# The back rotation of a diagonal scan: both products and the angle subtraction on VectorE, GpSimd left with loads

**Trace summary.** How to read it: one execution, slowest core, us unless ns; L and a number is a source line. 1 busy time by engine, 2 the same in 40 slices (tenths; PEclk the granted TensorE clock), 3 DMA queues, 4 the chain that set the end, 5 groups by cost and what they waited for, 6 DMA issues and landing times.

```text
span 859.2 us, 12856 instructions; the slowest of 8 cores (852.7 to 859.2 us)
## 1 busy us (share of the span) xinstructions
PE 758.7 (88%) x4748; PEld 389.4 (45%) x4748; DVE 397.9 (46%) x556; ACT 265.4 (31%) x492; POOL 105.1 (12%) x108
## 2 busy tenths in 40 slices
PE   0257856899988699989999999999999999999996
PEld 0234423454544245545555555555555544444442
DVE  4897856999994278822112112212211212322232
ACT  4947526154415255421111111111111111111111
POOL 4021193142122000010000000000000000000000
PEclk9988969899998799999999999999999999999998
DMA  9830031020109677642332324242322042233221
GB/s 219 230 109 31 1 49 26 2 39 8 55 2 179 162 239 270 173 85 50 53 60 40 71 37 74 38 74 37 70 41 37 1 138 108 98 125 120 98 74 73
DMA packets 24251, 73.00 MB, mean 85 GB/s; under 512 B 2816, under 2 KB 3712, under 8 KB 24192
## 3 DMA queue, kind: packets, MB, share of 16 engines
q0 software_dynamic: 10368, 24.12, 16.9%
q1 hardware_dynamic: 13536, 47.38, 16.4%
q10 hardware_dynamic: 288, 0.69, 0.4%
HBM read 78.13 MB, written 18.17 MB: 112 GB/s over the span
## 4 chain that ended last, share of the span: by engine, by line
PE 74%; DVE 9%; issue 6%; DMA 5%; ACT 3%; POOL 3%; DVEq 0%; ACTq 0%; SPq 0%; POOLq 0%
PE PSUM L413 38%; PE PSUM L427 19%; PE PSUM L398 7%; PE PSUM L295 7%; DMA WOUT<-wout 3%; PE PSUM L275 1%; DMA XR<-x 1%; DVE S L873 1%; ACT JNK L478 1%; DVE XN L789 1%; POOL CLP L1158 1%; DVE S L861 1%; DVE S L878 1%; DVE CA L844 1%; PE PSUM L369 1%
## 5 line engine op out<-in xcount | busy, mean ns | idle before, releaser
L413 PE MATMUL PSUM<-XT,WGU 128*128 128x436 bf16 (+1 forms) x1760 | 325.6, 348 | 2.4 <-ACT SIL L730 2.4
L413 PEld LDWEIGHTS PSUM<-XT,WGU 128*128 128x128 bf16 x1760 | 172.3, 98 | 154.8 <-issue 4.5
L1086 DVE TENSOR_TENSOR ACT<-PSUM,SIL 128x436 bf16<-128x436 f32 (+1 forms) x110 | 67.1, 611 | 254.7 <-PE PSUM L413 253.1
L427 PE MATMUL PSUM<-WD,ACT 128*128 128x512 bf16 x748 | 161.6, 379 | 1.0 <-DVE ACT L1086 1.0
L295 PE MATMUL PSUM<-XT,WIN 128*128 128x436 bf16 (+1 forms) x640 | 129.5, 363 | 22.8 <-ACT XC L542 9.3
L730 ACT ACTIVATE SIL<-PSUM 128x436 f32<-128x436 f32 (+1 forms) x110 | 58.6, 534 | 260.7 <-PE PSUM L413 260.6
L427 PEld LDWEIGHTS PSUM<-WD,ACT 128*128 128x128 bf16 x748 | 73.1, 98 | 89.5 <-issue 1.4
L295 PEld LDWEIGHTS PSUM<-XT,WIN 128*128 128x128 bf16 x640 | 63.5, 102 | 85.9 <-issue 38.2
L275 PE MATMUL PSUM<-IDB,XN 128*128 128x128 bf16 x272 | 25.4, 249 | 52.8 <-DVE XN L789 47.9
L398 PE MATMUL PSUM<-WOUT,MIX 128*128 128x512 bf16 x272 | 63.8, 391 | 7.7 <-DMA WOUT<-wout 7.7
L1096 DVE TENSOR_TENSOR X1R<-PSUM,X1R 128x512 f32<-128x512 f32 x34 | 23.5, 691 | 84.1 <-PE PSUM L427 84.1
(11 more groups left out here) (143 smaller groups left out, 580.5 us busy)
## 6 DMA issues: line engine op xcount, KB each, us to landing
WGU<-wgu POOLq DMA_DIRECT2D x22, 512.0 KB, 6.3
XR<-x SPq DMA_DIRECT2D x17, 512.0 KB, 8.9
X<-x SPq DMA_DIRECT2D x17, 512.0 KB, 5.0
x_s<-X SPq DMA_DIRECT2D x17, 512.0 KB, 3.0
X1R<-x_s SPq DMA_DIRECT2D x17, 512.0 KB, 4.0
y<-YO SPq DMA_DIRECT2D x17, 512.0 KB, 2.9
WD<-wd POOLq DMA_DIRECT2D x22, 256.0 KB, 7.0
WIN<-win POOLq DMA_DIRECT2D x16, 256.0 KB, 7.4
```

Source lines behind the costliest of these rows:

```text
L413: mm = e.matmul(PSUM[:, b, 0:hi - lo], lhsT=WGU[f % 3][:, gi, k, :], rhs=XT[:, k, lo:hi], start=(k == 0), stop=(k == 7))
L427: mm = e.matmul(PSUM[:, b, :], lhsT=ACT_[f][:, t * 128:(t + 1) * 128], rhs=WD[f][:, half * 512:(half + 1) * 512], start=(f == 0), stop=(f ...
L1086: e.tensor_tensor(out=ACT_[f][:, lo:hi], in0=PSUM[:, b, 0:hi - lo], in1=SIL[(5 * f + q) % 2][:, 0:hi - lo], op=MUL).then_inc(ACV.sem, ACV. ...
```

**Timings so far.**

- median of 3 runs: 859.01 us (858.88 to 860.76)
- the profiled execution's own time: 860.97 us
- its span (slowest of 8 cores; all: 852.7 to 859.2): 859.2 us
- TensorE matmuls busy: 758.7 us, 88%
- VectorE busy: 397.9 us, 46%
- ScalarE busy: 265.4 us, 31%
- GpSimd busy: 105.1 us, 12%
- chain that ended last: TensorE, VectorE, issue, DMA, ScalarE, GpSimd: 74%, 9%, 6%, 5%, 3%, 3%

**Task.**

```python
def hybrid_layer(x, ...):
    xn = rms_norm(x, norm_mix)
    proj = xn @ w_in
    b_g, c_g, xc, u = jnp.split(proj, [W_CONV, 2 * W_CONV, 3 * W_CONV], axis=-1)
    conv_out, conv_new = short_conv_group(b_g, c_g, xc, conv_past, conv_w)   # b_g * conv3(c_g * xc)
    ssm_out, hr, hi = s5_group(u, ...)
    x = x + jnp.concatenate([conv_out, ssm_out], axis=-1) @ w_out
    hn = rms_norm(x, norm_ffn)
    return x + (jax.nn.silu(hn @ w_gate) * (hn @ w_up)) @ w_down, conv_new, hr, hi

def s5_group(u, ...):
    lam_bar = jnp.exp(lam * dt)
    bu = jnp.einsum('gph,blgh->blgp', b_bar, uf.astype(jnp.complex64))
    bu = bu.at[:, 0].add(lam_bar * h0)
    _, h = lax.associative_scan(_ssm_combine, (a, bu), axis=1)               # h_t = lam_bar h_{t-1} + bu_t
    y = jnp.einsum('ghp,blgp->blgh', c_mat, h).real + d_skip * uf
    z = jax.nn.gelu(y.reshape(bsz, L, W_SSM))
    gate = jax.nn.sigmoid(z @ w_glu.astype(f32) + b_glu.astype(f32))
    return (z * gate).astype(u.dtype), jnp.real(h_last), jnp.imag(h_last)
```

**Modification.** The sine product of the back rotation moves from GpSimd to VectorE, right behind the cosine product, and part 4 waits for it there. The subtraction of whole turns moves from GpSimd to VectorE: for groups 0 and 1 right behind their rounding in the preparation, for groups 2 and 3 behind part 4 of the first half of steps 1 and 2. GpSimd keeps, in the steps, only the loads it had between its products.

```diff
@@ scalar: angles, sines @@
                 if j >= 2:
-                    e.wait_ge(*LV(("cm", j - 2, 1)))
-                    e.wait_ge(*RTP((j - 2, 1)))
+                    e.wait_ge(*LV(("sm", j - 2, 1)))
...
-                e.wait_ge(*PP(("turn", j)))
+                e.wait_ge(*TBV(("t", j)))
@@ vector @@
+            def unturn(j):
+                e.wait_ge(*TBV(("r", j)))
+                e.tensor_tensor(out=t3(SIN[j % 2]), in0=t3(SIN[j % 2]), in1=t3(COS[j % 2]), op=SUB).then_inc(
+                    TBV.sem, TBV.up(("t", j)))
...
                 if part == 3:
                     e.wait_ge(*LV(("sc", j, hk)))
                     e.tensor_tensor(out=f4(S2), in0=f4(S1), in1=cb, op=MUL).then_inc(LV.sem, LV.up(("cm", j, hk)))
+                    e.tensor_tensor(out=f4(S3), in0=f4(S1), in1=sn, op=MUL).then_inc(LV.sem, LV.up(("sm", j, hk)))
                 if part == 4:
-                    e.wait_ge(*LV(("cm", j, hk)))
-                    e.wait_ge(*RTP((j, hk)))
+                    e.wait_ge(*LV(("sm", j, hk)))
...
             turn(0)
+            unturn(0)
             ub(4)
             tt(f4(CLR), f4(CLR), f4(CLP), SUB, "clr", "clp0")
...
             turn(1)
+            unturn(1)
             for q in range(5):
                 vx(0, q)
...
                 scan_part(i, 0, 4)
+                if 0 < i < 3:
+                    unturn(i + 1)
                 scan_part(i, 1, 0)
@@ gpsimd @@
-            def unturn(j):
-                e.wait_ge(*TBV(("r", j)))
-                e.tensor_tensor(out=t3(SIN[j % 2]), in0=t3(SIN[j % 2]), in1=t3(COS[j % 2]), op=SUB).then_inc(
-                    PP.sem, PP.up(("turn", j)))
-
-            def back(j, hk):
-                sn = SIN[j % 2][:, 2 * hk:2 * hk + 2, :].unsqueeze(1).to_broadcast([128, 2, 2, NCP])
-                e.wait_ge(*LV(("sc", j, hk)))
-                e.tensor_tensor(out=f4(S3), in0=f4(S1), in1=sn, op=MUL).then_inc(RTP.sem, RTP.up((j, hk)))
...
-            unturn(0)
             e.wait_ge(*PV("clr"))
             e.tensor_tensor(out=f4(CLP), in0=c4(O_CI), in1=l4(L9R), op=MUL).then_inc(PP.sem, PP.up("clp"))
...
-            unturn(1)
             for i in range(4):
-                back(i, 0)
-                if 0 < i < 3:
-                    unturn(i + 1)
                 for n in ((10, 11), (12, 13, 14), (15,), ())[i]:
                     load_win(n)
-                back(i, 1)
             e.wait_ge(*PJ((11, 4)))
             e.wait_ge(*PJ((7, 4)))
             for k in range(4):
                 e.dma_start(out=WGLU[:, k, :], in_=wglu_d[k]).then_inc(LDGLU.sem, LDGLU.up(k, 16))
             e.wait_ge(*ES("es"))
             for k in range(8):
                 e.dma_start(out=WOUT[k][:, :], in_=wout_d[k]).then_inc(LDWO.sem, LDWO.up(k, 16))
@@ sync @@
-            e.wait_ge(*LV(("cm", 2, 1)))
-            e.wait_ge(*RTP((2, 1)))
+            e.wait_ge(*LV(("sm", 2, 1)))
             load_x2(0)
             load_x2(1)
-            e.wait_ge(*LV(("cm", 3, 1)))
-            e.wait_ge(*RTP((3, 1)))
+            e.wait_ge(*LV(("sm", 3, 1)))
             load_x2(2)
             load_x2(3)
```

More of the change, by code:

```diff
@@ L224, in program @@
                              "acv", "y1v", "yov", "ktv", "tbv"))
-        PP, MKP, CHP, RTP = (sig(n) for n in ("pp", "mkp", "chp", "rtp"))
+        PP, MKP, CHP = (sig(n) for n in ("pp", "mkp", "chp"))
         BK = Banks()
```

**Outcome.** The edit hardly moved the run time (-0.49%).

The kernel after takes 854.98 us (median), beside 859.51 us for the kernel before in the same comparison: ratio 0.9951, 95% interval 0.9934 to 0.9969, so about 4.2 us or 0.5% faster.

The account below looks back on a forecast made before the run. VectorE and TensorE were taken to bound the kernel by turns up to the output projection. Loss ahead and gains in the steps made -1.9 us, with w_out about 4 us earlier: about -6 us, 853.2 us, range 849.0 to 857.5.

Parts of the forecast that it names:

- the larger part of the gain behind the steps: Before the output projection: gate weights begun some 28 us earlier on idle queues, so w_out lands about 4 us earlier.
- The gain in the steps: Steps over the groups: VectorE no longer waits for or contends with GpSimd's products; 4.2 us gained over the four steps.
- step 0: First step over the groups: no wait for GpSimd's sine product and a shorter cosine product with its partner, -2.0 us.
- steps 1 and 2: Middle steps: VectorE saves about 2 us each, but TensorE waited for it only 0.89 us, so -0.9 us each.
- step 3: Last step over the groups: forecast to give -0.4 us.
- The loss forecast ahead of the steps: Preparation ahead of the convolution products: the moved angle subtractions on VectorE cost +2.3 us net.
- the second angle subtraction: Behind the second angle reduction on VectorE: waits for GpSimd's 2.10 us copy, then takes about 1.2 us; +3.0 us.
- the first one: Angle subtraction for the first group: on VectorE it no longer stretches work on the chain, -0.7 us.

**Why the prediction was right, and which of its terms was too small.**

**The main cause is the earlier load of the gate weights.** The forecast put the larger part of the gain behind the steps: freed of its products, GpSimd would begin these loads 28 us earlier on idle queues, and w_out, which stands behind them, would land about 4 us earlier. That held. In the kernel before, the loads ran when the DMA engines were full. The table by stretch (time; busy time of TensorE, its weight loads, VectorE, ScalarE, GpSimd; granted TensorE clock; DMA share; GB/s), kernel before and then after:

```profile
225.00:258.00 33.00, 28.96 (x480) 15.78 (x468) 32.79 (x42) 7.63 (x15) 5.47 (x4) 0.99 0.07 29
258.00:292.00 34.00, 24.24 (x188) 11.92 (x188) 12.23 (x40) 16.41 (x29) 6.11 (x12) 0.85 0.97 204
```

```profile
225.00:258.00 33.00, 28.62 (x475) 15.64 (x464) 32.49 (x45) 7.62 (x15) 2.12 (x4) 0.98 0.16 31
258.00:292.00 34.00, 29.22 (x193) 13.73 (x194) 10.96 (x37) 16.20 (x29) 4.76 (x9) 0.86 0.95 197
```

From 225 to 258 us the DMA engines of the kernel before were 7% busy, and from there to the arrival of w_out 97%. After the change the 0.5 MB of gate weights moves in the idle stretch (16%), begun at 229.12 us instead of 257.17 us. w_out itself is begun 0.6 us behind the sample states in both kernels, but the last of its loads landed 25.3 us behind its issue instead of 28.6 us. The wait of TensorE for w_out fell from 7.7 to 3.6 us in the mean of the cores. Moving the four loads alone, with every product left on GpSimd, made the kernel 3.4 us faster (856.07 us), and the new arithmetic alone, with the loads held where they were, 0.9 us (858.31 us); the whole change makes 4.2 us.

**The gain in the steps was sized right in the sum, and by step partly by luck.** The forecast took 2.0 us off step 0, 0.9 us off steps 1 and 2 each, where TensorE had waited no longer than that, and 0.4 us off step 3: 4.2 us. Measured from the first product of step 0 to the end of the sample states, it is 4.0 us (124.2 to 120.3 us). By step, from VectorE's first product to the next step's, it is 1.9, 1.6 and 1.1 us gained in steps 0 to 2; step 3, to the end of the sample states, became 0.6 us longer. So step 0 came out as forecast, steps 1 and 2 gave 0.9 us more together, and step 3 took 1.0 us back. VectorE saved more in the middle steps, where even a 2-element instruction beside GpSimd's subtraction took 2.31 us in the kernel before and takes 0.17 us now:

```profile
176.30 2.75 POOL L1123 TENSOR_TENSOR SIN<-SIN,COS 128x1024 f32<-128x1024 f32 x1 [1.83 <-DVE COS L815]
176.76 2.31 DVE L892 TENSOR_TENSOR ZPO<-S,S 128x2 f32<-128x2 f32 x1
```

Part of that went into a new wait of VectorE for TensorE, 0.51 us where TensorE's projections had been waiting for VectorE, and part only put VectorE further ahead of TensorE: from TensorE's first output matmuls (L369) of step 3 to the end of the sample states the slowest cores took 22.1 us before and 22.0 us after.

**The loss forecast ahead of the steps was too small, and this is the term that was mis-sized.** The forecast had the second angle subtraction wait for GpSimd's copy and then run, +3.0 us, less 0.7 us for the first one, +2.3 us. From the first rounding to step 0 it measured +3.2 us. Both of the forecast's parts came out: in the mean of the cores the stretch from the second rounding to the convolution products grew from 5.0 to 7.8 us, +2.8 us, and that from the first rounding to the second shrank from 16.7 to 16.1 us, -0.6 us. With the second subtraction alone put back on GpSimd the first of these stretches is 5.0 us again, and the kernel takes 850.98 us, 4.2 us less than with it on VectorE. The trace accounts for 3.0 us of that; the rest lies within the intervals.

What the forecast did not have is TensorE's clock. The steps start 3.7 us later than before. Besides the 2.2 us net of the two terms, 0.6 us is spread ahead of the first instruction that changed, and 0.95 us lies between the first convolution product and step 0, where VectorE waits for TensorE's projections. For one core of the kernel before and one of the kernel after, these are the start of the projections with TensorE's wait ahead of it, and the table by stretch of their first 7.5 us:

```profile
123.60 7.50 PE L295 MATMUL PSUM<-XT,WIN 128*128 128x436 bf16 x40 [2.19 <-DVE VX L827]
123.60:131.10 7.50, 7.50 (x44) 3.88 (x48) 1.59 (x3) 1.51 (x3) 6.83 (x5) 1.00 0.02 3
```

```profile
123.21 10.44 PE L295 MATMUL PSUM<-XT,WIN 128*128 128x436 bf16 x40 [5.41 <-DVE VX L831]
123.21:130.71 7.50, 7.50 (x25) 3.31 (x26) 0.98 (x2) 0.99 (x2) 4.87 (x3) 0.60 0.00 0
```

Over the eight cores of each of five kernels (before, after and the three variants), the stretch from the first convolution product to step 0 goes with the granted clock of these 7.5 us: 10.8 us on the eight cores at 1.00 (2.4 GHz; the lower level is 1.2 GHz), 12.1 to 12.3 us at 0.80 to 0.82, 12.5 us at 0.77, 12.8 us at 0.73, and 13.4 to 13.7 us at 0.60 to 0.65. The mean clock was 0.81 in the kernel before and 0.69 in the kernel after. So the clock carries these 0.95 us. Why it was lower stays open. In the kernel after TensorE idled 5.0 to 5.8 us just ahead, instead of 2.2 to 2.3 us; but with the subtraction back on GpSimd, and idle times of 2.2 to 3.0 us, the mean was 0.71, and with the loads alone moved, which leaves everything up to here as before, it was 0.91 in the one execution profiled.

**The sum.** Means of the cores: +3.7 us ahead of the steps, -4.0 us in them, -4.4 us from the end of the sample states to the start of the output projection, and -1.2 us behind that, which the forecast did not have. To rounding that is the -5.8 us between the mean spans of the two profiled executions. The ratio of the runs gives -4.2 us, so the terms, read from one execution of each kernel, carry some 1.6 us that the runs do not repeat.

**Why the products were dear beside GpSimd.** In the kernel before the cosine product took 3.15 us beside GpSimd's product, and in the kernel after it takes 1.22 us without one. The moved subtraction took 2.72 us: it began with 1.64 us of GpSimd's copy left and ended 1.08 us behind it. The Trainium skill, SBUF — State Buffer, section "SBUF: two separate sides", says that a VectorE instruction with two SBUF inputs and a GpSimd instruction that reads SBUF share one pair of ports under an exclusive lock, which the first to start holds for its whole instruction. The trace agrees with both durations.

**What to carry to other kernels.**

When an engine that also begins loads is freed, look first at what stands behind its arithmetic in program order: here four loads moved in the program, with no arithmetic touched, gave 3.4 us where the whole change gives 4.2 us. Work taken over by VectorE is cheap inside a stage where GpSimd is then silent, and dear where GpSimd still runs; a 1.2 us instruction cost 2.8 us in front of the products that TensorE waits for. Before calling a loss swallowed, follow it to the next shared point: here 3.2 us lost between the first moved instruction and the steps hid most of the 4.0 us won inside them, and undoing one instruction's move made the kernel 4.2 us faster. And compare single executions from the last instruction that is the same in both: 0.6 us of the later start stood there already.

**What the runs showed of the hardware.**

Two GpSimd instructions in direct succession left VectorE no gap. Kernel after, GpSimd and VectorE in order of time:

```profile
114.30 3.57 POOL L1159 MEMSET KT<- 128x4096 bf16 x1
116.82 5.04 DVE L814 TENSOR_SCALAR COS<-SIN 128x1024 f32<-128x1024 f32 x1 [1.90 <-ACT SIN L524]
117.75 3.57 POOL L1161 MEMSET CH<- 128x4096 f32 x1
```

The rounding began 1 us before the first clearing ended (117.87 us), yet it waited for the second one too, to 121.32 us, and took 5.04 us instead of the 0.69 us that the same instruction took for the first group. Between the instructions that followed, GpSimd waited for a semaphore and left 0.17 to 0.19 us idle; in one of these gaps the subtraction came through, and GpSimd's next instruction took 2.66 us, instead of 1.89 us in the kernel before. The rounding took 5.02 to 5.05 us on every core of the five kernels.

The clock at the start of the output projection was higher where TensorE's wait ahead of it was short. In the first 8 us of that projection the kernel before, after idle times of 6.3 to 9.1 us, was granted 0.64 to 0.83 of full speed and ran 24 to 32 matmuls; two cores of the kernel after, after 2.3 us, were granted 1.00 (2.4 GHz) and ran 38, and its other six, after 3.1 to 4.5 us, 0.79 to 0.84. Over the five kernels, the time from the first matmul of the projection to the end was 562.2 to 563.8 us on the eight cores granted 1.00, and 564.9 to 566.9 us on the eight granted 0.63 to 0.69. This fits the unforecast 1.2 us behind that point, but no run changes the clock alone. The wait does not fix the clock either: in the kernel before, waits of 7.5 and 7.75 us were followed by 0.83 and 0.64.
